# First norm of a two-block kernel: four modulation buffers, modulation by feature column after the transpose

## The reference, cut to what the change touches

D = 1024 features; x and ctx are 256 tokens each; mod_w is 1024 x 6144, in float32.

## Time and profile before

| what | value |
|---|---|
| time, median of 3 runs | 1931.67 us (1928.92 to 1936.48) |
| profiled execution, its own time | 1917.69 us |
| profiled execution, span | 1915.9 us |
| TensorE matmul busy | 1742.4 us (91%) |
| VectorE busy | 1081.8 us (56%) |
| ScalarE busy | 757.2 us (40%) |
| mean granted TensorE clock | 0.94 of full speed |
| TensorE busy tenths, first 6 of 40 slices of the span | 5 5 9 9 9 9 |
| granted TensorE clock in tenths, same slices | 8 6 9 9 9 9 |
| DMA GB/s, same slices | 284 177 164 283 203 78 |

### The profile page before, as it was taken

The page is one execution under the profiler, slowest core; times in us unless marked ns, Lnnn a source line. Parts: engine busy times, 40 slices in busy tenths (PEclk is TensorE's granted clock), DMA queues, the critical chain, the costliest instruction groups (busy, mean ns, idle before and its releaser), DMA issues.

```text
span 1915.9 us, 26646 instructions
## 1 busy us (share of the span) xinstructions
PE 1742.4 (91%) x11391; PEld 1500.2 (78%) x11391; DVE 1081.8 (56%) x1263; ACT 757.2 (40%) x835; POOL 197.6 (10%) x233
## 2 busy tenths in 40 slices
PE   5599989778568889999999999999999999999997
PEld 1378876556458689899999999877899977799996
DVE  5736646456566754665555555666644565654555
ACT  1224314443143343333343333455534455544344
POOL 0002260341232000070000000000000000000000
PEclk8699999786679889999999999999999999999999
DMA  7548540000333534455455555542454544335551
GB/s 284 177 164 283 203 78 1 6 20 4 80 87 139 206 130 176 163 185 180 176 176 188 189 193 178 176 166 105 146 191 176 186 166 176 110 143 177 198 196 67
DMA packets 150239, 289.66 MB, mean 151 GB/s; under 512 B 32431, under 2 KB 35582, under 8 KB 150121
## 3 DMA queue, kind: packets, MB, share of 16 engines
q1 hardware_dynamic: 135224, 270.47, 40.3%
q0 software_dynamic: 4960, 13.94, 2.5%
q10 hardware_dynamic: 9936, 3.54, 0.7%
HBM read 281.56 MB, written 6.37 MB: 150 GB/s over the span
## 4 chain that ended last, share of the span: by engine, by line
PE 79%; DVE 10%; ACT 3%; issue 3%; DVEq 2%; DMA 2%; ACTq 1%; POOLq 0%; SPq 0%; POOL 0%
PE psum L201 22%; PE psum L203 21%; PE psum L202 21%; DVE w_low L171 2%; PE psum L1365 1%; PE psum L1337 1%; PE psum L272 1%; DVE blk L1069 1%; PE psum L271 1%; PE psum L266 1%; ACT w_high L166 1%; DVE outer L1066 1%; PE psum L684 1%; DVE AtE L1059 1%; DVE w_low L189 1%
## 5 line engine op out<-in xcount | busy, mean ns | idle before, releaser
L171 DVE TENSOR_TENSOR w_low<-raw,w_high 128x4096 fp32r<-128x4096 f32 x105 | 464.9, 4428 | 314.6 <-ACT w_high L166 312.3
L166 ACT ACTIVATE w_high<-raw 128x4096 fp32r<-128x4096 f32 x107 | 386.6, 3615 | 274.7 <-DMA raw<-in_moe_w_dram 141.0
L201 PE MATMUL psum<-act_high,w_high 128*128 128x256 f32 (+1 forms) x1176 | 337.3, 287 | 5.8 <-DVE w_low L171 5.8
L202 PE MATMUL psum<-act_low,w_high 128*128 128x256 f32 (+1 forms) x1176 | 336.3, 286 | 0.0
L203 PE MATMUL psum<-act_high,w_low 128*128 128x256 f32 (+1 forms) x1176 | 336.3, 286 | 0.0
L201 PEld LDWEIGHTS psum<-act_high,w_high 128*128 128x128 f32 x1176 | 227.7, 194 | 11.4 <-issue 10.1
L202 PEld LDWEIGHTS psum<-act_low,w_high 128*128 128x128 f32 x1176 | 227.6, 194 | 1.2
L203 PEld LDWEIGHTS psum<-act_high,w_low 128*128 128x128 f32 x1176 | 227.5, 193 | 0.7
L203 PE MATMUL psum<-actA_high,w_low 128*128 128x256 f32 x512 | 144.9, 283 | 0.0
L202 PE MATMUL psum<-actA_low,w_high 128*128 128x256 f32 x512 | 144.9, 283 | 0.0
L201 PE MATMUL psum<-actA_high,w_high 128*128 128x256 f32 x512 | 144.8, 283 | 0.0
(11 more groups left out here) (490 smaller groups left out, 3131.3 us busy)
## 6 DMA issues: line engine op xcount, KB each, us to landing
raw<-in_moe_w_dram SPq DMA_DIRECT2D x48, 2048.0 KB, 8.3
raw<-in_w_in_dram SPq DMA_DIRECT2D x20, 2048.0 KB, 8.1
raw<-in_w_up_dram SPq DMA_DIRECT2D x16, 2048.0 KB, 8.8
raw<-in_w_down_dram SPq DMA_DIRECT2D x16, 2048.0 KB, 7.7
modw<-in_mod_w_dram SPq DMA_DIRECT2D x12, 2048.0 KB, 11.2
raw<-in_w_out_dram SPq DMA_DIRECT2D x6, 2048.0 KB, 8.4
raw<-in_w_gate_dram SPq DMA_DIRECT2D x4, 2048.0 KB, 8.5
gates_d<-gstage ACTq DMA_DIRECT2D x8, 256.0 KB, 6.4
```

What stands on the lines that cost most here:

```text
L166: act.activation(WH[n % NSLOT][:, 0:elems], RAW[n % NSLOT][:, 0:elems], ACT.Copy).then_inc(s_wh, 1)
L171: dve.tensor_tensor(WL[n % NSLOT][:, 0:elems], RAW[n % NSLOT][:, 0:elems], WH[n % NSLOT][:, 0:elems].bitcast(F32), ALU.subtract).then_inc( ...
L201: pe.matmul(o, aH, wH, start=start, stop=False)
L202: pe.matmul(o, aH, wL, start=False, stop=False)
```

The core of the diff:

```diff
+    xT = early.take("xT", [P, KT, 2 * T])
...
+    for i in range(2):
+        modw.append(sb(f"modw{2 + i}", [P, KT, PW], F32, slot0_off + 32 * KB + 16 * KB * i))
+    low = Region(act_off + 16 * KB, 16 * KB)
+    macc_c = low.take("macc_c", [P, 2, PW])
+    hbuf = low.take("hbuf", [P, 2, D])
+    junk = low.take("junk", [P, D])
+    brow = Region(act_off, KB).take("brow", [7 * KT, P])
...
+    def mod_here(q, m):
+        if m < 4:
+            q.wait_ge(s_modw[m], 16)
+        else:
+            q.wait_ge(s_modw[m % 2], 16 * (m // 2))
+
     def mod_load(sp, m):
-        if m >= 2:
-            sp.wait_ge(s_macc, m - 1)
-            sp.wait_ge(s_mread, min(m - 1, 4))
-        sp.dma_start(modw[m % 2][:, :, :],
+        if m >= 4:
+            sp.wait_ge(s_macc, m - 3 if m < 6 else m - 1)
+            sp.wait_ge(s_mread, min(m - 3, 4))
+        sp.dma_start(modw_of(m)[:, :, :],
                      a["mod_w"][0][:, PW * m:PW * (m + 1)].rearrange("(p k) n -> p k n", p=P)
-                     ).then_inc(s_modw[m % 2], 16)
+                     ).then_inc(s_modw[m if m < 4 else m % 2], 16)
 
     def mod_sum(dve, m):
 
-        dve.wait_ge(s_modw[m % 2], 16 * (m // 2 + 1))
+        mod_here(dve, m)
         if m >= 2:
             dve.wait_ge(s_mps, m - 1)
-        w = modw[m % 2]
+        w = modw_of(m)
         sides = [(0, macc)] + ([(1, macc_c)] if m < 4 else [])
         for side, acc in sides:
             dve.tensor_scalar(acc[:, m % 2, :], w[:, 0, :], ccs[:, side, 0:1], None, ALU.mult)
-        for k in range(1, KT):
+        for k in range(1, DK if m < 4 else KT):
             dve.drain()
-            for side, acc in sides if k < KT // 2 else sides[:1]:
+            for side, acc in sides:
                 i = dve.scalar_tensor_tensor(out=acc[:, m % 2, :], in0=w[:, k, :],
                                              scalar=ccs[:, side, k:k + 1], in1=acc[:, m % 2, :],
                                              op0=ALU.mult, op1=ALU.add)
+            if m == 0 and k == 2:
+                dve.wait_ge(s_sqrt, 1)
+                dve.reciprocal(stat[:, 12:16], stat[:, 8:12])
+                dve.drain().then_inc(s_rstd, 1)
         i.then_inc(s_macc, 1)
 
+    def mod_direct(pe, m):
+
+        mod_here(pe, m)
+        for c in range(4):
+            o = 8 * m + 2 * c
+            for k in range(DK, KT):
+                i = pe.matmul(psum[:, 7, o:o + 2], modw[m][:, k, P * c:P * (c + 1)], ccs[:, :, k],
+                              start=(k == DK), stop=(k == KT - 1))
+        i.then_inc(s_mread, 1)
+
+    def mod_columns(pe, m):
+
+        pe.wait_ge(s_macc, m + 1)
+        for c in range(4):
+            for side, acc in ((0, macc), (1, macc_c)):
+                o = 32 + 8 * m + 2 * c + side
+                i = pe.matmul(psum[:, 7, o:o + 1], acc[:, m % 2, P * c:P * (c + 1)], ones[:, 0:1],
+                              start=True, stop=True)
+        i.then_inc(s_mps, 1)
...
+    def mod_finish(dve):
+
+        dve.wait_ge(s_mps, 4)
+        dve.tensor_copy(mraw, psum[:, 7, 0:15 * KT])
+        dve.drain().then_inc(s_mev, 4)
+        cols = mcol.rearrange("p m c s -> p (m c) s")
+        dve.tensor_tensor(cols.rearrange("p q s -> p (q s)"), mraw[:, 0:32], mraw[:, 32:64], ALU.add)
+        dve.drain()
+        dve.tensor_tensor(cols, cols, mraw[:, 64:80].unsqueeze(2).to_broadcast([P, 16, 2]), ALU.add)
+        dve.drain()
+        dve.scalar_tensor_tensor(out=scale1, in0=scale1, scalar=1.0,
+                                 in1=mraw[:, 112:120].unsqueeze(2).to_broadcast([P, KT, 2]),
+                                 op0=ALU.add, op1=ALU.mult)
+        dve.drain().then_inc(s_mcol, 1)
...
+        sp.dma_start(brow[0:6 * KT, :], a["mod_b"][0].rearrange("(r n) -> r n", n=P)).then_inc(s_cc, 16)
+        sp.dma_start(brow[6 * KT:7 * KT, :], a["norm1_g"][0].rearrange("(r n) -> r n", n=P)).then_inc(s_cc, 16)
+        for dst, src in ((xres, a["x"]), (ctx_in, a["ctx"])):
+            sp.dma_start(dst[:, :, :], src[0].rearrange("(t p) d -> p t d", p=P)).then_inc(s_x, 16)
+        for m in range(4):
             mod_load(sp, m)
-            if m == 2:
-                for dst, src in ((xres, a["x"]), (ctx_in, a["ctx"])):
-                    sp.dma_start(dst[:, :, :], src[0].rearrange("(t p) d -> p t d", p=P)).then_inc(s_x, 16)
-            if m >= 2 and m < 4:
-                load_panel(sp, m - 2, full_panel(a["w_in"][0], W_IN[m - 2][0]))
+        for n in range(2):
+            load_panel(sp, n, full_panel(a["w_in"][0], W_IN[n][0]))
+        for m in range(4, 6):
+            mod_load(sp, m)
         for n, (col, width, what) in enumerate(W_IN):
             if n == 2:
-                sp.wait_ge(s_hT, NU_T)
+                sp.wait_ge(s_macc, 4)
+                sp.wait_ge(s_mread, 4)
             if n >= 2:
                 load_panel(sp, n, full_panel(a["w_in"][0], col, width))
...
+        dve.wait_ge(s_ssq, 1)
+        dve.tensor_scalar(stat[:, 4:8], stat[:, 0:4], 1.0 / D, EPS, ALU.mult, ALU.add).then_inc(s_var, 1)
         for m in range(4):
             mod_sum(dve, m)
-            if m == 2:
-                dve.drain()
-                dve.wait_ge(s_ssq, 1)
-
-                dve.tensor_scalar(stat[:, 4:8], stat[:, 0:4], 1.0 / D, EPS, ALU.mult, ALU.add).then_inc(s_var, 1)
-        dve.wait_ge(s_sqrt, 1)
-        dve.reciprocal(stat[:, 12:16], stat[:, 8:12])
-        dve.wait_ge(s_mev, 4)
-        dve.wait_ge(s_small, 16)
-        for side in range(2):
-            dve.scalar_tensor_tensor(out=mbc[:, 2 * side + 1, :], in0=mbc[:, 2 * side + 1, :], scalar=1.0,
-                                     in1=g1[:, :], op0=ALU.add, op1=ALU.mult)
-        dve.drain()
-        for t in range(2 * NT):
-            if t >= 2:
-                dve.wait_ge(s_hT, 2 * (t - 1))
-            dve.scalar_tensor_tensor(out=hbuf[:, t % 2, :], in0=token_tile(t), scalar=stat[:, 12 + t:13 + t],
-                                     in1=mbc[:, 2 * (t // NT) + 1, :], op0=ALU.mult, op1=ALU.mult)
-            dve.drain()
-            dve.tensor_tensor(hbuf[:, t % 2, :], hbuf[:, t % 2, :], mbc[:, 2 * (t // NT), :],
-                              ALU.add).then_inc(s_h, 1)
-            if t >= 1:
-                front_low(dve, t - 1)
-        front_low(dve, 2 * NT - 1)
+        split_low(dve, 0, KT * W_IN[0][1])
+        mod_finish(dve)
+        for g in range(4):
+            dve.wait_ge(s_hH, 2 * g + 2)
+            dve.tensor_tensor(piece(actL, g), piece(xT, g), piece(actH, g).bitcast(F32), ALU.subtract
+                              ).then_inc(s_hL, 2)
         for n in range(len(W_IN)):
-            split_low(dve, n, KT * W_IN[n][1])
+            if n > 0:
+                split_low(dve, n, KT * W_IN[n][1])
             if n + 4 < N_MOD:
...
         act.activation(ccs[:, :, :], cc[:, :, :], ACT.Sigmoid).then_inc(s_sig, 1)
-        for m in range(2):
-            mod_evac(act, m)
         act.wait_ge(s_x, 32)
         for t in range(2 * NT):
             i = act.activation(junk[:, :], token_tile(t), ACT.Square, accum_out=stat[:, t:t + 1])
@@ -396,13 +423,24 @@
         act.drain().then_inc(s_ssq, 1)
         act.wait_ge(s_var, 1)
         act.activation(stat[:, 8:12], stat[:, 4:8], ACT.Sqrt).then_inc(s_sqrt, 1)
-        for m in range(2, 4):
-            mod_evac(act, m)
-        for u in range(NU_T):
-            act.wait_ge(s_hT, u + 1)
-            act.activation(hT_dst(actH, u), psum[:, u % RB, :].rearrange("p (k n) -> p k n", n=P),
-                           ACT.Copy).then_inc(s_hH, 1)
+        act.wait_ge(s_rstd, 1)
+        for t in range(2 * NT):
+            if t >= 2:
+                xT_out(act, t - 2)
+            act.activation(hbuf[:, t % 2, :], token_tile(t), ACT.Copy, scale=stat[:, 12 + t:13 + t]
+                           ).then_inc(s_h, 1)
+        for t in range(2 * NT - 2, 2 * NT):
+            xT_out(act, t)
         split_high(act, 0, KT * W_IN[0][1])
+        act.wait_ge(s_mcol, 1)
+        for g in range(4):
+            side, half = g // 2, g % 2
+            for k in range(4 * half, 4 * half + 4):
+                ts = slice(T * side, T * (side + 1))
+                act.activation(xT[:, k, ts], xT[:, k, ts], ACT.Identity, scale=scale1[:, k, side:side + 1],
+                               bias=shift1[:, k, side:side + 1])
+            act.drain()
+            act.activation(piece(actH, g), piece(xT, g), ACT.Copy).then_inc(s_hH, 2)
...
+    def xT_out(act, t):
+        for u in (2 * t, 2 * t + 1):
+            act.wait_ge(s_hT, u + 1)
+            act.activation(hT_dst(xT, u), psum[:, u % RB, :].rearrange("p (k n) -> p k n", n=P),
+                           ACT.Copy).then_inc(s_xT, 1)
...
+        pe.wait_ge(s_cc, 80)
+        pe.transpose(psum[:, 7, 8 * KT:15 * KT], brow[:, :], ident[0:7 * KT, 0:7 * KT])
+        pe.wait_ge(s_ccs, 1)
+        mod_direct(pe, 0)
         for u in range(NU_T):
             t, half = u // 2, u % 2
             pe.wait_ge(s_h, t + 1)
@@ -460,7 +505,10 @@
```

(110 more changed lines are left out.)

## The result

| | before | after |
|---|---|---|
| time, median of 6 runs each | 1926.56 us (1917.83 to 1936.48) | 1902.87 us (1892.53 to 1912.54) |
| profiled execution: own time, span | 1917.69, 1915.9 us | 1896.59, 1894.9 us |
| first projection starts on TensorE (trace) | 88.26 us | 66.05 us |
| VectorE busy | 1081.8 us | 1056.7 us |
| ScalarE busy | 757.2 us | 768.4 us |

The ratio of the times is 0.9877, with a 95% interval of 0.9841 to 0.9912: 23.7 us less, between 17 and 31. The single runs of either kernel lie up to 20 us apart, so in what follows the start of the first projection, read from the trace, carries the fine differences; the times are held against the whole gain only.

What follows compares the result with a forecast made beforehand. The prediction took a serial chain of panel load, sum, reduction and eviction, then token work and weight split, to bound the kernel before the first projection; starting near 60 us, 28 us earlier, gave 1904 us, range 1893 to 1916 us.

Steps and rivals of the forecast that it cites:

- 7.3 us gap: Ahead of the first projection: the first weight panel is split only after the tokens are turned; the change removes this late split.
- The free modulation buffers: In the panel loads: the change removes the wait for a free modulation buffer; a panel then follows every 6 us.
- That the start reaches the end: After the first projection starts: TensorE is nearly gapless, so what the start gains should reach the end.
- the price of TensorE's small matmuls: Three direct sums and four column sums on TensorE: 80 weight loads at about 0.25 us, so 20 us, ending at 55 us.
- The reciprocal: Norm at the start: squares end at 20 us, the first panel's sum gives the reciprocal at 24.5 us.
- the 5.5 us forecast: Between column sums and first projection: joining the columns costs 1.5 us, the first piece 4 us by estimate.
- way to the other side: Early loads: x and ctx land last, near 44 us, small matmuls cost double; start past 100 us, time 1946 us; slower 0.02.
- the forecast gain of 28 us: Start of the first projection: TensorE starts near 60 us instead of 88.3 us, 28 us earlier.

## Why the prediction was right in the time and 6 us off in the start

The main cause of the outcome, 1926.56 to 1902.87 us (ratio 0.9877, 0.9841 to 0.9912), is that the first projection starts on TensorE at 66.05 us instead of 88.26 us, and it does so because two pieces of work that stood between the last modulation panel and the projection, VectorE's row modulation of the tokens and the split of the first weight panel, left that path. From the last panel to the projection 25.6 us passed before and 6.3 us after, 19.4 us of the 22.2. The starts, one step at a time:

| kernel | first projection starts | earlier than the row above by |
|---|---|---|
| before | 88.26 us | |
| before, only with the first weight panel split early | 80.46 us | 7.8 us |
| changed, with the tokens turned behind the panels | 69.60 us | 10.9 us |
| changed | 66.05 us | 3.55 us |
| changed, with two modulation buffers | 65.86 us | 0.2 us |

- **The early split** was read from the 7.3 us gap ahead of the first matmul and is worth 7.8 us alone. Put late again in the changed kernel it moves the start to 81.30 us, 15.2 us later: there four pieces of modulation, which otherwise run beside the projection, come ahead of the split on ScalarE.
- **Modulation by feature column** lies in the largest step, 10.9 us, which holds all else that differs between the two kernels as well: the order of the loads, VectorE's and TensorE's shares of the sums, and the wait for pieces. No run took it alone. Of the 10.9 us, 4.9 us come up to the last panel (62.11 us in the kernel before with the early split, 57.20 us with the tokens turned behind the panels), where the evictions of spread rows (0.60 us and 0.59 us for a panel) no longer stand between TensorE's panels; 6.0 us come behind it, where VectorE's passes over the token tiles are gone.
- **Tokens turned first** is worth 3.55 us, and not by the order alone: behind the transposes TensorE's small matmuls ran at twice the pace for a while, which saved 4.2 us.
- **The free modulation buffers**, which the prediction named first among the removed waits, are worth nothing here: with two buffers VectorE waited 12.7 us for panels instead of 0.4 us, and the start stayed (65.86 us).
- **That the start reaches the end** was right for the whole change: 22.2 us earlier at the first projection, 21.0 us at the end of the profiled execution, 23.7 us in the medians. For its parts it is not shown: a start 15.2 us later, from the late split, ended 9.9 us later in the profiled execution, and a start 6.4 us earlier, with VectorE taking six steps of eight, ended 10.3 us later (1905.2 against 1894.9 us) with a median 2.0 us lower.

The step that failed is the price of TensorE's small matmuls. The prediction took "80 weight loads at about 0.25 us, so 20 us" for three direct sums and four column sums, and had TensorE start near 60 us. It took the price from the transposes, which the profile counts once for each instruction. The new float32 matmuls are run in two passes, each with a weight load: 64 of them in the source are 128 in the profile. That was to be read before the change, where a partition sum of one instruction (L271) is counted `x2` in the chain of waits:

```profile
23.29 1.13 PE psum L271 x2
```

So there were 160 loads, at 0.213 us for a pass (3.41 us for 16) in the stretch with a granted clock of 0.50 and 0.105 us (1.68 us for 16) with 1.00; together 29.9 us, from 29.85 to 59.76 us. The clock was not the miss, since the transposes' price came from a stretch at 0.50 too (63 to 80 us of the kernel before, 8 transposes in 1.98 us), but it decided what the second pass cost: at 0.105 us all 160 would have taken 16.8 us by estimate, within the 20 us. With VectorE taking six steps of eight in place of four, which takes half of the two-column matmuls away, the start fell to 59.69 us.

What stands ahead erred the other way and hid half of that. The reciprocal was forecast for 24.5 us and came near 20.2 us, because x and ctx, first in the queue, had landed at 10.7 us and not at 14.5 us; so TensorE got to the column sums at 29.85 us and not at 35 us. From the last column sum to the first matmul 6.3 us passed, against the 5.5 us forecast. The prediction's way to the other side had x and ctx landing last and small matmuls at double cost; the second came close to true, the first did not. Of the forecast gain of 28 us, 22.2 us came at the start. That the forecast time of 1904 us fell within about 1 us of the measured one was luck: 28 us were taken from a median of 1931.67 us, where 23.7 us from 1926.56 us, the median over all six runs, were measured, and the two errors cancel.

## What to carry to other kernels

Ask of a stage what ends it last before pricing what it waits for: buffers and earlier loads bring nothing to a stage that TensorE's own queue paces, while work moved from behind the last arrival to before it brings its length where its engine has room there. The weight split, moved into idle time of ScalarE and VectorE, brought 7.8 us for a gap of 7.3 us; the token transposes, moved in front of panels that TensorE itself paces, brought 3.55 us. When a reduction is turned so that the big operand is stationary and one or two columns move, price it by weight loads, count the passes that the profile shows for that type, and take the rate from a stretch at the same clock. Scale and shift by feature fold into a per-partition scale and bias after a transpose, which saves spreading rows over the partitions.

## What the runs showed of the hardware that was not expected

- Float32 matmuls with one or two moving columns cost about as much as their weight loads: from 39.26 to 59.70 us of the changed kernel, at a granted clock of 0.50, the matmuls were busy for 20.44 us and the loads for 20.40 us, 0.213 us a pass. At 1.00 it was 0.105 us (16 passes in 1.68 us).
- TensorE being busy did not keep the clock up. In the changed kernel the granted clock was 1.00 behind the token transposes (16 passes in 1.68 us from 29.85 us). TensorE then did nothing but these small matmuls, without a gap; the clock fell near 34 us, and from 39.26 to 59.7 us it was 0.50 with TensorE busy for 20.44 of 20.44 us. The page "TensorE: Matmul & The Clock Gate" of the Trainium skill (section "Part 1: The HAM clock gate") lets the clock rise with TensorE's activity; this trace does not agree, if busy time in the profile is taken for activity.
- The printed granted clock is not to be trusted by itself at the start of a trace. With the tokens turned behind the panels, the rows show 1.00 from 16 to 57 us, but 32 passes took 6.83 us there, the same as in the changed kernel under 0.50. The changed kernel's own first 32 passes took 6.96 us from 16.26 us, also under a printed 1.00. The same page of the Trainium skill (section "Seeing it yourself") warns that the trace's clock events are unreliable; this trace agrees in so far as its printed clock does not fit those 6.83 us, and why it does not is not shown.
